# Low halves of normalised activations: from a VectorE subtraction to a TensorE matmul and a ScalarE copy

**Profile.** One profiled execution on the slowest core, in us unless ns is written; L12 is line 12 of the kernel. 1 busy time (PEld: TensorE's weight loads), 2 busy tenths in 40 slices (PEclk: granted clock), 3 DMA queues, 4 the chain that ended last, 5 costly groups with the idle time before them and its releaser, 6 DMA issues.

```text
span 3047.1 us, 55921 instructions
## 1 busy us (share of the span) xinstructions
PE 2957.6 (97%) x22084; PEld 2603.3 (85%) x22084; DVE 1797.7 (59%) x2375; ACT 1453.1 (48%) x2241; POOL 13.1 (0%) x28
## 2 busy tenths in 40 slices
PE   7999999999999999999999999999999999999997
PEld 7888887788888888889999997999977888888886
DVE  4555565565554555564667665566667545555555
ACT  4544454344443444435566664456653434444342
POOL 0000000000000000000000000000000000000000
PEclk9999999999999999999999999999999999999999
DMA  6333334455555555543343433544335555555553
GB/s 214 109 116 111 103 112 144 175 191 189 192 188 191 189 193 191 190 162 136 121 139 132 139 134 136 178 142 137 127 125 219 189 193 187 193 187 191 189 187 111
DMA packets 156999, 491.86 MB, mean 161 GB/s; under 512 B 15584, under 2 KB 50528, under 8 KB 155776
## 3 DMA queue, kind: packets, MB, share of 16 engines
q1 hardware_dynamic: 154032, 476.18, 46.0%
q0 software_dynamic: 2224, 11.69, 1.0%
q10 hardware_dynamic: 544, 1.05, 0.1%
HBM read 486.76 MB, written 2.10 MB: 160 GB/s over the span
## 4 chain that ended last, share of the span: by engine, by line
PE 91%; DVE 5%; ACT 2%; issue 1%; DMA 0%; ACTq 0%; SPq 0%; DVEq 0%
PE pp L422 45%; PE mp L422 11%; PE pp L406 8%; PE mp L406 8%; PE pp L408 4%; PE mp L408 4%; PE mp L821 1%; PE mp L785 1%; PE mp L769 1%; PE mp L761 1%; DVE wl L1358 1%; ACT wh L888 1%; PE mp L827 1%; PE mp L582 0%; PE mp L566 0%
## 5 line engine op out<-in xcount | busy, mean ns | idle before, releaser
L1358 DVE TENSOR_TENSOR wl<-raw,wh 128x1024 fp32r<-128x1024 f32 (+1 forms) x936 | 1101.3, 1184 | 843.0 <-ACT wh L888 839.8
L888 ACT CAST wh<-raw 128x1024 fp32r<-128x1024 f32 (+1 forms) x936 | 943.9, 1018 | 856.3 <-PE pp L422 283.4
L422 PE MATMUL pp<-aT,wh 128*128 128x256 f32 x4704 | 898.1, 291 | 11.4 <-DVE wl L1358 6.7
L422 PEld LDWEIGHTS pp<-aT,wh 128*128 128x128 f32 x4704 | 733.4, 192 | 27.7 <-issue 7.4
L422 PE MATMUL pp<-aT,wl 128*128 128x256 f32 x2352 | 665.7, 283 | 0.0
L422 PEld LDWEIGHTS pp<-aT,wl 128*128 128x128 f32 x2352 | 450.3, 191 | 0.0
L406 PE MATMUL pp<-aT,wh 128*128 128x512 f32 x1024 | 364.8, 400 | 0.6 <-issue 0.4
L422 PE MATMUL pp<-wh,hTh 128*128 128x512 f32 x896 | 358.5, 400 | 4.0 <-DVE wl L1358 2.6
L406 PE MATMUL mp<-aT,wh 128*128 128x512 f32 x1024 | 360.0, 396 | 0.0
L422 PE MATMUL pp<-wh,hTl 128*128 128x512 f32 x896 | 349.6, 390 | 0.0
L422 PE MATMUL pp<-wl,hTh 128*128 128x512 f32 x896 | 349.1, 390 | 0.0
(11 more groups left out here) (301 smaller groups left out, 2671.9 us busy)
## 6 DMA issues: line engine op xcount, KB each, us to landing
raw<-in_w_dram SPq DMA_DIRECT2D x800, 512.0 KB, 3.3
raw<-in_w_dram SPq DMA_DIRECT2D x136, 384.0 KB, 3.5
ws<-in_ln_dram POOLq DMA_DIRECT2D x8, 1024.0 KB, 7.6
out_dram<-xres SPq DMA_DIRECT2D x8, 256.0 KB, 2.0
ws<-in_lora_dram POOLq DMA_DIRECT2D x8, 192.0 KB, 3.5
xres<-in_x_dram ACTq DMA_DIRECT2D x2, 512.0 KB, 6.2
xres<-in_x_dram SPq DMA_DIRECT2D x2, 512.0 KB, 7.1
ws<-in_c_dram POOLq DMA_DIRECT2D x1, 576.0 KB, 6.9
```

Source lines behind the costliest of these rows:

```text
L422: last = mm(o, lhs, rhs, start=opens and m == 0, stop=end and kk == 1 and m == 2, skip_group_check=True)
L888: nc.scalar.copy(wh[:, q % RING, :, 0:width], raw[:, q, :, 0:width]).then_inc(S("hi_ready"), 1)
L1358: tt(wl[:, q % RING, :, 0:width], raw[:, q, :, 0:width], f(wh[:, q % RING, :, 0:width]), ALU.subtract).then_inc(S("lo_ready"), 1)
```

**Starting point.**

- time, median of 3 runs: 3047.07 us (3045.55 to 3051.02)
- time of the profiled execution: 3048.84 us
- its span: 3047.1 us
- PE busy: 2957.6 us, 97%
- DVE busy: 1797.7 us, 59%
- ACT busy: 1453.1 us, 48%
- chain that ended last: PE 91%, DVE 5%, ACT 2%
- PE busy and granted clock, 611.0 to 618.2 us: 3.99 us of 7.20, 0.53
- PE busy and granted clock, 618.2 to 622.0 us: 3.80 us of 3.80, 0.54
- PE busy and granted clock, 622.0 to 636.0 us: 14.00 us of 14.00, 1.00
- L1438 and L1442, normalising a tile, each x32: median 746 and 752 ns
- L1371, the subtraction of a tile, x32: median 684 ns

**Reference program.**

```python
for layer in range(DEPTH):                       # DEPTH = 2
    if layer % 2 == 0:
        ...                                      # attention + rwkv7, then @ ev_w_out
    else:
        h = gated_deltanet(x @ od_w_in[o], ...).astype(x.dtype) @ od_w_out[o]
    x = layer_norm(DN_ALPHA * x + h.astype(x.dtype), ln1_g[layer], ln1_b[layer])
    x = layer_norm(DN_ALPHA * x + sq_relu_mlp(x, mlp_w1[layer], mlp_w2[layer]).astype(x.dtype),
                   ln2_g[layer], ln2_b[layer])

def layer_norm(x, g, b):
    xf = x.astype(jnp.float32)
    mu = jnp.mean(xf, axis=-1, keepdims=True)
    var = jnp.mean(jnp.square(xf - mu), axis=-1, keepdims=True)
    return ((xf - mu) * lax.rsqrt(var + LN_EPS) * g + b).astype(x.dtype)
```

**Patch.** In the three `new_x` that follow a layer norm, the low half of a tile is no longer VectorE's subtraction. TensorE leaves the transposed tile's accumulation open, waits for ScalarE's high half, and adds minus identity times it (`less_high`) into the same bank; ScalarE copies what is left to `aTl`. TensorE does this for a pair of tiles after the pair's second transposition. VectorE's `new_x` keeps the normalising operations alone, and its tiles are spread over the yields: four, two, two instead of six, two, none. The `minus` matrix is made once on ScalarE.

```diff
@@ TensorE, new_x @@
                     for e in range(4):
-                        last = nc.tensor.transpose(mb[r % 4][:, e * P:(e + 1) * P],
-                                                   xres[:, t, (4 * c + e) * P:(4 * c + e + 1) * P], ident)
+                        last = nc.tensor.matmul(mb[r % 4][:, e * P:(e + 1) * P],
+                                                xres[:, t, (4 * c + e) * P:(4 * c + e + 1) * P], ident,
+                                                start=e == 0, stop=k == 0, is_transpose=True, skip_group_check=True)
                     last.then_inc(S("xT" if r < 7 else "x_transposed"), 1)
+
+                def less_high(r):
+                    c, t = divmod(r, TT)
+                    pe.wait_ge(S("xhi"), 8 * k + r + 1)
+                    mm(mb[r % 4][:, :], minus[:, :], aTh[:, 4 * c:4 * c + 4, t * P:(t + 1) * P], start=False, stop=True,
+                       skip_group_check=True).then_inc(S("xrest"), 1)
 
                 for y, tiles in enumerate(TILES[min(k, 1)]):
                     for r in tiles:
                         turn(r)
+                        if k and r % 2:
+                            less_high(r - 1)
+                            less_high(r)
 
                     pe.wait_ge(S("xlo"), 8 * k + 2 * y + 2)
                     yield
@@ ScalarE, new_x @@
                         nc.scalar.copy(aTh[:, 4 * c:4 * c + 4, t * P:(t + 1) * P],
                                        r2(mb[r % 4][:, :], a=4)).then_inc(S("xhi"), 1)
+                        if k and t:
+                            for t_ in range(TT):
+                                act.wait_ge(S("xrest"), 8 * (k - 1) + r + t_)
+                                nc.scalar.copy(aTl[:, 4 * c:4 * c + 4, t_ * P:(t_ + 1) * P],
+                                               r2(mb[(r - 1 + t_) % 4][:, :], a=4)).then_inc(S("xlo"), 1)
@@ ScalarE, once @@
+            act.wait_ge(S("ident_in"), 16)
+            go(minus[:, :], ident, ACT.Copy, scale=-1.0)
@@ VectorE, new_x @@
-                norm(0)
-                norm(1)
                 for r in range(4):
-                    norm(r + 2)
-                    low(r)
-                yield
-                for r in range(4, 6):
-                    norm(r + 2)
-                    low(r)
+                    norm(r)
+                yield
+                norm(4)
+                norm(5)
+                yield
+                norm(6)
+                norm(7)
                 if k in (1, 3):
                     dve.wait_ge(S("x_ready"), 8 * k)
                     dve.sem_inc(S("ws_free"), 1)
-                yield
-                low(6)
-                low(7)
                 yield
                 yield
```

More of the change, by code:

```diff
@@ L79 @@
 C1_N = 384
-WS = 53215 - 36864 - C_SHARED - 32
+WS = 53215 - 36864 - C_SHARED - 32 - P
 class Steps:
@@ L188, in trunk @@
         small = sb("small", [P, 16])
+        minus = sb("minus", [P, P], F32R)
         ppf, mpf = (ctx.enter_context(nc.psum_tensor(name, [P, 4 * WIDE], F32)) for name in ("pp", "mp"))
```

**After the run.** Slower: a run takes 0.57% more time than it did.

The changed kernel takes 3065.49 us (median of 6 runs, 3062.51 to 3068.09) against 3047.06 us before; the ratio is 1.0057, with a 95% interval of 1.0047 to 1.0067. By that ratio it is slower by 17.4 us (0.0057 x 3047), with an interval from 14.3 to 20.4 us; the plain difference of the two medians is 18.4 us. The profiled execution took 3064.07 us, its span is 3062.4 us.

The account below looks back on a forecast made before the run. TensorE (97% busy) was taken to bound the kernel; about 4 us later at unit 4 behind each of three norms made 12 us, 3059 us, taken as 3058 for some clock recovery. Range 3048 to 3066 us.

Parts of the forecast that it names:

- VectorE's freed time is worth nothing: Behind each norm: eight VectorE subtractions of about 0.69 us go; fourth tile ready at 616.9, not 617.5 us, gain lost.
- The restart, from a norm's first operation to the first unit, loses 1.0 us, which an earlier clock may give back: Behind the first norm: TensorE awaits the fourth tile's high copy and multiply; first unit near 619.3 instead of 618.32 us.
- Unit 2 (the first behind the second pair) starts 1.7 us later, unit 4 about 4 us: Second and third pair: high copies, subtractions and late normalising chain; unit 2 near 628.0 us, unit 4 near 637 us.
- Three norms, 12 us: Behind the first three layer norms: unit 4's delay of about 4 us each adds to 12 us, giving 3059 us.
- The clock may recover some, so 3058 instead of 3059: TensorE's granted clock, about half speed until 622 us, may rise earlier; forecast taken as 3058 us instead of 3059.
- The rival by which an earlier clock and VectorE's freed time win 1.5 us per norm: Restart: clock rises some 3 us sooner, VectorE's freed 5.5 us hide the rest; 3042 us; faster given 0.06.
- Later units are bound by TensorE, so the delay is kept, and the sum needs no further term: Units behind unit 4: bound by TensorE, so its delay of about 4 us per norm stays, 12 us in all.

**Why the prediction was right in direction and short in size.**

The forecast was 3058 us, in a range of 3048 to 3066, with slower as the likeliest; the kernel took 3065.5 us, near the top of the range. It was slower mainly for the reason given, the waits behind the three norms, and these cost what was forecast; the sum was too small because of what came behind them.

**The main cause.** Of 17.4 us, 13.1 come behind the three norms (14.2 in a second trace), and 11.8 of them (11.9) are there when unit 4 starts, the first unit of weights behind the third pair of tiles. That is 3.9 us per norm, because TensorE stands at the second and third pair of tiles where it used to go on at once. Before, it transposed a pair in 0.80 us and went back to the weight units, with ScalarE's copies and VectorE's subtractions beside it. Now it waits twice per pair, as the timeline after the first norm shows:
```profile
626.10 0.66 PE L473 MATMUL mp<-cc,xres 128*128 128x128 f32 x4 [0.57 <-DVE xres L1458]
...
627.43 0.50 PE L483 MATMUL mp<-aT,minus 128*128 128x512 f32 x1 [0.45 <-ACT aT L912]
```
The first wait is for the second tile's normalising, the second for its high copy, and 2.84 us pass from the first transposition (624.93) to the next unit (627.77). With VectorE's order alone put back (six tiles normalised ahead of the first splits, not four), the delays fell from 13.1 to 7.1 us; with the matmuls with minus identity alone left out, to 6.9 us; with both, nothing was left (3.3 us less than before), and the kernel took 3045.7 us, a ratio of 0.9996 (0.9987 to 1.0005) to the kernel before. So the two halves of the cause are of about equal weight, and they overlap: alone they bring back 6.0 and 6.2 us, together 16.4.

**Point by point.**

- *VectorE's freed time is worth nothing.* Right. VectorE had 5.5 us per norm less to do, but used it to stand: 4.52 us until ScalarE's weight cast, with four tiles still to be normalised. Work taken off an engine helps only if what waits for that engine comes next in its order, and here the change put the splits in between.
- *The restart, from a norm's first operation to the first unit, loses 1.0 us, which an earlier clock may give back.* Right in both. The first unit started 1.30, 0.75 and 1.30 us later behind the three norms. In the restart of the first norm TensorE was busier (5.65 us of 7.20 instead of 3.99). In the 3.8 us from 7.19 us behind each norm's first operation, the granted clock was 0.70, 1.00 and 0.75 instead of 0.54, 0.67 and 0.50. Behind the first norm the second pair's transposes then began 14.56 us behind the norm's first operation, against 14.48 before. The loss of 1.30 us was given back almost wholly there, and more than wholly behind the other two norms, where the second pair began 0.39 and 1.04 us earlier than before. The Trainium skill, TensorE: Matmul & The Clock Gate, "What's actually happening", says that the throttled state is the default and that activity lifts it; this trace agrees, with 0.50 behind an idle time of 5.25 us and 1.00 once the units run.
- *Unit 2 (the first behind the second pair) starts 1.7 us later, unit 4 about 4 us.* Right: 2.12 and 4.43 us behind the first norm, 1.7 and 3.9 us in the mean of the three. The chain was the one foreseen: weight casts behind ScalarE's low copies, splits behind the casts, normalising behind the splits.
- *Three norms, 12 us.* Right: 11.8 and 11.9 us at the start of unit 4 in two traces. Until the first addition to the residual behind each norm it grew to 13.1 and 14.2 us. In both traces 1.4 us of this growth comes behind the third norm, where the rest of the MLP's half turn took 79.1 us instead of 77.7. The three traces with the matmuls with minus identity have the longer time there, the four without them the shorter one; behind the first norm all seven have the longer one. Whether the change brings it is open.
- *The clock may recover some, so 3058 instead of 3059.* Right in the restart, of no help to the sum. The earlier clock covered the late start of the first unit; at the next pairs TensorE waited for VectorE and ScalarE, and the clock was full there already (1.00 from 622 to 636 us). The rival by which an earlier clock and VectorE's freed time win 1.5 us per norm failed at these waits: with both halves of the cause taken out, 3.3 us over three norms were won.
- *Later units are bound by TensorE, so the delay is kept, and the sum needs no further term.* This is the step that failed. The delay is kept, but the loop of the second MLP loses more: at two turns TensorE stands for 1.51 and 1.78 us with no releaser in the profile (1.77 and 1.41 us in a second trace). The kernel before has no such standstill. The kernel before with nothing but 24 transpositions issued twice, behind the same three norms where the change adds its 24 matmuls, has them too, of 1.50 and 1.42 us at the same turns, and takes 6.7 us more (3.7 to 9.8). The sum lacked a term for the longer program of the engine that bounds the kernel.

The Trainium skill, Runtime: NRT & Kernel Launch, "Instruction fetch mechanics", says that each engine streams its program in blocks of 16 KiB and that a taken branch to a block that isn't held forces a fetch before execution goes on. The traces fit this in part: the instruction queue moved 160 packets and 2.62 MB (16.4 KB each), and the standstills lie 1.3 us behind the turn in the changed kernel's first case (from 2687.57 to 2688.88 us) and came when code was added ahead of the loop. The queue moved the same 160 packets in the kernels without standstills, so its traffic tells nothing between them. That the fetch is what TensorE waits for was not isolated: the profile only says that it waited for nothing that it records.

**What stays open.** 13.1 us behind the norms and 3.3 us of standstills make 16.4 us of the 17.4; in the profiled execution, though, the second MLP's loop lost only 1.86 us net of the standstills: the half turn with the standstill of 1.78 us took 90.9 us, where the kernel before took 90.6 without one, so the rest of it was quicker. In the kernel with doubled transpositions 3.8 us of 6.7 aren't placed. Taken by that kernel's time, an estimate for the whole is 11.8 us at the pairs and 6.7 us for the longer program, 18.5 us, inside the measured interval of 14.3 to 20.4. The two gaps are of the size by which executions of one kernel differ (3062.5 to 3068.1 us for the changed one).

**What to carry to other kernels.**

Moving work from a side engine to the bounding one isn't paid by the moved work alone: eight matmuls per norm, of 0.51 us each in the median and partly overlapped, came with a delay of 3.9 us, about half of it because TensorE's program now asks for another engine's result between two of its own instructions (0.45 us of idle time at a pair, besides the matmuls). Putting other work of TensorE between would be the thing to try next; it was not tried here. And where a side engine is relieved, its order is to be read anew: what the bounding engine waits for next (here the normalising) should come ahead of work that itself waits for a third engine (here the splits).

**What the runs showed of the hardware that was not expected.**

- A few further instructions ahead of a loop changed the time of the loop's turns on TensorE: standstills of 2.9 to 3.4 us over two turns of the second MLP in the four traces of kernels with 24 further matmuls, none over 0.5 us at those turns in the three traces of kernels without. The turns of the first MLP, with eight of the 24 ahead of them, have none over 0.5 us in any trace.
- The first half of an undisturbed turn of the MLP's loop (the products that make the hidden layer) takes one of two times in these traces, about 89.0 or 90.6 us, in the kernel before too (90.61, 89.01 and 88.97 us in its first MLP). What chooses between them is not known; it is a part of the scatter from execution to execution.
- Behind two short waits of TensorE (0.89 and 0.80 us, with 0.65 us of transposes between) the granted clock fell to its lower level in one place, and the next unit's matmuls took 0.64 instead of 0.39 us. Behind waits of 0.90 and 0.79 us at the third norm of the same trace it stayed at 1.00, so such waits may bring it down and need not.
